# Four heads of tile 0 ahead of tile 1 in the first pass of a decoder step

## The chip, the cores and the metric

The program runs on one core of one Trainium2 chip. The metric is the device time of one execution in microseconds (us). The kernel before takes 4120.9 us, the median of three runs from 4119.53 to 4121.97.

## What is computed

The reference is one step of a decoder of two layers for two groups of requests: a prompt of 512 tokens and 8 samples of 8 tokens, all with 1024 channels. Each layer has a mixer (seven input projections, a short convolution, a spatial gate, three output projections), a cross-attention into 256 memory tokens, and a retrieval over 16384 one-neuron experts. The change touches the last:

```python
q = jnp.einsum('td,de->te', t, w_pq).reshape(T, PEER_HEADS, 2, PEER_HALF)       # 8 heads, 2 halves of 128
s = jnp.einsum('thpk,hpnk->thpn', q, sub_keys)                                  # 128 scores for each half
s1, i1 = lax.top_k(s[:, :, 0], PEER_TOPK)                                       # 16 of 128, each half
s2, i2 = lax.top_k(s[:, :, 1], PEER_TOPK)
top_s, pos = lax.top_k(s1[..., :, None] + s2[..., None, :], PEER_TOPK)          # 16 of the sums: expert indices
a = gelu(einsum('td,ted->te', t, take(peer_u, idx)));  out = einsum('te,ted->td', softmax(top_s) * a, take(peer_v, idx))
```

Every token picks 8 x 16 = 128 experts. For each pick a row of 1024 floats is gathered from peer_u and another from peer_v, so a tile of 128 tokens moves 128 x 2 gathers of 512 KB.

## The kernel before

**Passes and tiles.** Tokens lie in tiles of 128. Passes 0 and 2 run tiles 0 and 1 (256 columns) through layers 1 and 2, passes 1 and 3 run tiles 2, 3 and the samples (320 columns). The dense work of a pass is called its trunk. The expert work of one pass runs beside the trunk of the next one.

**Steps.** The expert work is cut in steps, one for each pick m. GpSimd (POOL) gathers the u row of pick m and then the v row of pick m - 8 (line 981), into two rings of 8 rows. VectorE multiplies the u row with the token and sums it up (a dot product, line 1781). ScalarE turns four dot products into weights (lines 1480 and 1482). The weighted v row is added either by VectorE (line 1797), or by TensorE, as a product with a diagonal matrix that ScalarE makes (line 1498 makes it, line 1049 uses it); the first 40 picks of pass 0 are all TensorE's. So a v row's place in the ring comes free when the sum of the pick 8 before it is done, and a u row's when its dot product is done.

**What sets the order.** Each engine's program is written out in order. Each block of trunk work has a place in steps, from `places`; ahead of its work on a block an engine first does its share of the expert work up to that place (`peer_to`). For pass 0 the places of the heads' scores are a row of eight numbers. PSUM banks are given out in a fixed turn (`plan_jobs`), in the tail of pass 0 by the list `FIRST_TAIL`.

**The tail of pass 0.** The names: ("pq", c) is query block c (128 of the 2048 query channels), of both tiles or of tile 0 alone; ("qb", c) is block c of tile 1 alone; ("sc", h) and ("sb", h) are the scores of head h, of both tiles or tile 0, and of tile 1 alone; ("n", 2, i) is the transposed norm of tile i; ("xo", i) the attention's output. Head h needs blocks 2h and 2h + 1. On TensorE line 1145 is a query block of one tile, line 1076 one of both tiles, line 1154 a score of one tile, line 1391 one of both tiles, line 1065 transposes, line 1132 the attention output. ScalarE empties each of them from PSUM (lines 1520 and 1717).

**Head groups on VectorE.** For tile 0 the choice of the 16 best is made in groups of heads, (0), (1), (2, 3), (4, 5), (6, 7), by `top_group`, each cut in 9 segments. Between two segments VectorE does the dot products up to a step that `head_window` spreads evenly between two places. The indices (line 1913) come at the end of a group; POOL waits for them before the first pick of a head.

**Weights.** The query weights are four loads of 2 MB by SP (line 943), for blocks 0 to 3, 4 to 7, 8 to 11 and 12 to 15, into a ring of two places. A load is issued when the last reader of the one two before is done (`plan_units`). After the last score of pass 0, SP loads the parameters of pass 1 (PAR), for which TensorE waits ahead of its next job; that job's place is step 48, so a long run of sums stands behind it.

Of the kernel before, what the change touches and what calls it, by code (L numbers as in the profile page):

```python
# [129 lines left out]
def groups_by_step(at):  # L130
# [5 lines left out]
              ("pq", 0, 4), ("pq", 1, 5), ("sc", 0, 0), ("xo", 1, 6), ("pq", 2, 2), ("pq", 3, 3), ("sc", 1, 4), ("n", 2, 1, 0),  # L136
              ("qb", 0, 2), ("qb", 1, 3), ("qb", 2, 4), ("qb", 3, 5), ("pq", 4, 0), ("pq", 5, 1), ("sb", 0, 2), ("sb", 1, 3)]
# [111 lines left out]

def places(p):  # L250
# [93 lines left out]
def plan_units(index):  # L344
# [91 lines left out]
def decoder_step(nc, A, O):  # L436
# [20 lines left out]
    with ExitStack() as ctx:  # L457
# [549 lines left out]
        def _(pe):  # L1007
# [131 lines left out]
            def ask_tile(name, i, c):  # L1139

                begin(name)
                if c == 0 and not i:
                    await_unit((0, "pq", 0))
                for k in range(KC):
                    m = pe.matmul(ps[:, BANK[name], 0:P], slot((0, "pq", 0))[:, k, c * P:c * P + P], hT[:, k, i * P:(i + 1) * P],
                                  start=(k == 0), stop=(k == KC - 1))
                end(m)

            def score_tile(name, i, h):
# [3 lines left out]
                for j in range(2):  # L1153
                    m = pe.matmul(ps[:, BANK[name], j * P:(j + 1) * P], qp[h][:, j, i * P:(i + 1) * P], skT[:, 2 * h + j, :],
# [3 lines left out]
            def first_tail(norm_transposes):  # L1158
# [24 lines left out]
                for c in range(2, BLK):  # L1183
                    ask_tile((0, "pq", c), 0, c)
                score_tile((0, "sc", 1), 0, 1)
                norm_transposes(2, 1)
                for c in range(BLK):
                    ask_tile((0, "qb", c), 1, c)
                for c in range(BLK, BLK + 2):
                    project((0, "pq", c), c, hT)  # L1190
                for h in range(2):
                    score_tile((0, "sb", h), 1, h)

            def trunk(p):
# [188 lines left out]
                for h in range(0 if p else 2, PH):  # L1383
                    for c in queries_before(h):
# [18 lines left out]
        def _(act):  # L1403
# [118 lines left out]
            def trunk(p):  # L1522
# [120 lines left out]
                def first_tail():  # L1643
# [28 lines left out]
                    queries("qb", 1, range(BLK))
                    for c in range(BLK, BLK + 2):
                        evac((0, "pq", c), qp[c // 2][:, c % 2, 0:n], pf((0, "pq", c)))
                    for h in range(2):
                        scores("sb", 1, h)
# [32 lines left out]
                for h in range(0 if p else 2, PH):  # L1709
                    for c in queries_before(h):  # L1710
# [640 lines left out]
```

How the kernel before makes its waits and increments, by code:

```python
            def wait(self):  # L717
                self.eng.wait_ge(self.s, self.n)
# [5 lines left out]
        def await_job(eng, name):  # L724
            eng.wait_ge(job_done, JOB[name] + 1)
# [1 line left out]
        def await_evac(eng, name):  # L727
            eng.wait_ge({"act": act_evac, "dve": dve_evac, "row": row_spent}[owner[name]], TURN[name])
# [58 lines left out]
        def await_sum(eng, m):  # L787
            if m in on_pe:
                eng.wait_ge(v_on_pe, pe_turn[m] + 1)
            else:
                eng.wait_ge(v_on_dve, dve_turn[m] + 1)
# [4 lines left out]
        @block.sync  # L796
# [15 lines left out]
            def load_bias(p):  # L812
                if p > 1:
                    sp.wait_ge(u_read, pick_base(p - 2) + 2 * NSEL)
                sp.dma_start(bias_of(p), A["sg_b"][layer_of(p)].rearrange("g t -> (g t)").partition_broadcast(P)).then_inc(bias_in, 16)
# [33 lines left out]
            def store_values(p):  # L850
                l = layer_of(p)
                sp.wait_ge(vn_done, tiles_to(p, 2))
                sp.dma_start(O["new_sg_v_s"][l].rearrange("b l d -> (b l) d"), VT[0:NS, 2, :]).then_inc(vn_out, 16)
                await_evac(sp, (p, "zo"))
                sp.dma_start(O["new_state_conv_p"][l].rearrange("b j d -> (b j) d"), zlo[0:2, :]).then_inc(zlo_out, 16)
                sp.dma_start(O["new_state_conv_s"][l].rearrange("b j d -> (b j) d"),
                             zlo[2:2 + 2 * NSEQ, :]).then_inc(zlo_out, 16)
# [58 lines left out]
                    await_evac(sp, (0, "mx", KC - 1))  # L917
                elif u == apart_units[1]:
                    sp.wait_ge(mem_std, 1)
                elif SEAT[u] >= SLOTS:
```

## Time and profile before

| what | us |
|---|---|
| median of 3 runs | 4120.9 |
| profiled execution, device time | 4117.99 |
| its span in the trace | 4116.1 |
| TensorE busy | 3278.6 (80%) |
| VectorE busy | 2930.2 (71%) |
| GpSimd busy | 2637.2 (64%) |
| ScalarE busy | 1010.8 (25%) |
| all DMA | 1522.37 MB, mean 370 GB/s |

The busy shares are means over the whole span; no engine is full throughout. The gathers are 74.7% of the 16 DMA engines' time in the span, the loads and stores of SP 20.2%. Times in the rows below are counted from the start of the span. A row's duration of matmuls is modelled and overlaps a little with the next row; the difference of two starts is the safer number.

### The profile page before, as it was taken

The numbers are of one execution on the slowest core, as the hardware profiler recorded it, in microseconds if no ns is written. First come the engines' busy times: TensorE is split into PE (matmuls) and PEld (weight loads), VectorE is DVE, ScalarE is ACT, GpSimd is POOL, SyncE is SP. The second block draws the span as 40 slices with busy tenths as digits, with TensorE's granted clock in tenths as the row PEclk, the third lists the DMA queues.
The fourth block names the chain that finished last, engine by engine and source line by source line (L and its number), as shares of the span: only waits on it lengthen the run. The fifth ranks groups of instructions, "written<-read, shape, count | busy, mean of one in ns | idle before, by whom it ended". The sixth has DMA issues, their size and how long they took to land. (4 is left out here: it accounts for less than half of the span.)

```text
span 4116.1 us, 37106 instructions
## 1 busy us (share of the span) xinstructions
PE 3278.6 (80%) x11224; PEld 1945.1 (47%) x11224; DVE 2930.2 (71%) x5930; ACT 1010.8 (25%) x2939; POOL 2637.2 (64%) x2318
## 2 busy tenths in 40 slices
PE   9999989899789788775858769897777967756666
PEld 6876646665545236664344426664544422222211
DVE  2110588987667878787776789997768777676754
ACT  1001331121323321022223421121313322321233
POOL 0000475676567677787677686777757777777775
PEclk9999999999899999887979869898889999988877
DMA  6445799999999999999999989999999999999998
GB/s 223 143 143 194 269 351 381 372 403 406 379 402 408 384 400 405 403 404 407 409 405 401 404 313 401 404 403 406 353 404 405 409 409 409 407 411 410 409 410 334
DMA packets 462382, 1522.37 MB, mean 370 GB/s; under 512 B 41220, under 2 KB 45604, under 8 KB 462184
## 3 DMA queue, kind: packets, MB, share of 16 engines
q0 software_dynamic: 331776, 1208.11, 74.7%
q1 hardware_dynamic: 130408, 311.90, 20.2%
q8 instruction: 91, 1.49, 0.1%
q14 instruction: 107, 0.88, 0.1%
HBM read 1512.62 MB, written 7.23 MB: 369 GB/s over the span
## 5 line engine op out<-in xcount | busy, mean ns | idle before, releaser
L981 POOL DMA_INDIRECT urow<-in_peer_u_dram,idx x1152 | 1330.3, 1155 | 1012.6 <-DVE idx L1913 438.0
L981 POOL DMA_INDIRECT vrow<-in_peer_v_dram,idx x1152 | 1304.7, 1133 | 448.7 <-issue 317.7
L1049 PE MATMUL ps<-vrow,diag 128*128 128x512 f32 (+1 forms) x2068 | 990.2, 693 | 395.2 <-DMA vrow<-in_peer_v_dram,idx 336.0
L1076 PE MATMUL ps<-RH,W 128*128 128x256 f32 (+1 forms) x4544 | 1181.8, 422 | 123.3 <-DMA W<-in_w_in_dram 49.0
L1076 PEld LDWEIGHTS ps<-RH,W 128*128 128x128 f32 x4544 | 896.5, 199 | 415.8 <-issue 91.6
L1781 DVE CUSTOM_DVE_ANT_0 urow<-urow,T 128x1024 f32<-128x1024 f32 x712 | 869.0, 1223 | 213.2 <-DMA urow<-in_peer_u_dram,idx 171.7
L1797 DVE SCALAR_TENSOR_TENSOR X<-vrow,wts,X 128x1024 f32<-128x1024 f32 x590 | 758.7, 1286 | 132.7 <-issue 115.9
L1049 PEld LDWEIGHTS ps<-vrow,diag 128*128 128x128 f32 (+1 forms) x2068 | 333.5, 196 | 1000.7 <-issue 792.8
L1781 DVE CUSTOM_DVE_ANT_0 urow<-urow,ps 128x1024 f32<-128x1024 f32 x376 | 456.2, 1218 | 280.7 <-DMA urow<-in_peer_u_dram,idx 277.7
L1480 ACT ACTIVATE gel<-dots 128x4 f32<-128x4 f32 x288 | 58.9, 205 | 1857.9 <-DVE dots L1781 1834.7
L1076 PE MATMUL ps<-RB,W 128*128 128x256 f32 (+1 forms) x1024 | 253.5, 408 | 10.0 <-DMA W<-in_w_b_out_dram 3.5
L1498 ACT ACTIVATE diag<-ident,wts 128x128 f32<-128x128 f32 (+1 forms) x645 | 224.6, 372 | 129.4 <-PE ps L1049 125.2
L1482 ACT ACTIVATE wts<-gel,gate 128x1 f32<-128x1 f32 x1152 | 245.1, 283 | 9.3
L1076 PEld LDWEIGHTS ps<-RB,W 128*128 128x128 f32 x1024 | 195.2, 191 | 66.3 <-issue 6.5
L1098 PE MATMUL ps<-W,RV 128*128 128x512 f32 (+1 forms) x320 | 133.1, 621 | 51.1 <-DVE RV L2218 51.1
L1098 PE MATMUL ps<-W,RB 128*128 128x512 f32 (+1 forms) x384 | 162.2, 620 | 5.0 <-DVE RB L2141 3.1
L1098 PE MATMUL ps<-W,RH 128*128 128x512 f32 (+1 forms) x320 | 130.6, 605 | 16.5 <-DVE RH L2070 15.5
L1098 PEld LDWEIGHTS ps<-W,RV 128*128 128x128 f32 (+1 forms) x320 | 55.3, 189 | 127.0 <-issue 74.5
L1480 ACT ACT_TABLE_LOAD x76 | 97.5, 1283 | 66.4 <-issue 40.8
L1098 PEld LDWEIGHTS ps<-W,RB 128*128 128x128 f32 (+1 forms) x384 | 67.5, 189 | 97.3 <-issue 92.8
L1520 ACT ACTIVATE RB<-ps 128x256 f32<-128x256 f32 (+2 forms) x130 | 50.6, 417 | 246.6 <-PE ps L1076 218.6
L1781 DVE CUSTOM_DVE_ANT_0 urow<-urow,RV 128x1024 f32<-128x1024 f32 x64 | 78.1, 1224 | 43.6 <-DMA urow<-in_peer_u_dram,idx 41.7
(271 smaller groups left out, 2266.6 us busy)
## 6 DMA issues: line engine op xcount, KB each, us to landing
W<-in_w_in_dram SPq DMA_DIRECT2D x56, 2048.0 KB, 18.9
W<-in_w_pq_dram SPq DMA_DIRECT2D x16, 2048.0 KB, 19.0
urow<-in_peer_u_dram,idx POOLq DMA_INDIRECT x1152, 15.9
vrow<-in_peer_v_dram,idx POOLq DMA_INDIRECT x1152, 16.0
W<-in_w_a_out_dram SPq DMA_DIRECT2D x8, 2048.0 KB, 18.9
W<-in_w_b_out_dram SPq DMA_DIRECT2D x8, 2048.0 KB, 19.1
W<-in_w_mix_o_dram SPq DMA_DIRECT2D x8, 2048.0 KB, 14.1
W<-in_w_xq_dram SPq DMA_DIRECT2D x8, 2048.0 KB, 18.9
```

Source lines behind the costliest of these rows:

```text
L981: return pool.indirect_dma_start(ring[:, slot, :], None, table, bass.IndirectOffsetOnAxis(ap=idx[:, q % TSLOT, e:e + 1], axis=0))
L1049: o = pe.matmul(out, diag[:, pe_turn[m] % NDIAG, 0:rows], vrow[:, m % NV, b * 512:(b + 1) * 512], start=m in pe_first, stop=m in pe_last)
L1076: m = pe.matmul(pf(name), slot(u)[:, k, c % BLK * P:c % BLK * P + P], src[:, k, 0:ncols(name[0] % 2)], start=(k == 0), stop=(k == KC - 1))
L1098: m = pe.matmul(out, src[:, k, i * P:i * P + rows], row_slot((p, kind, n))[:, k % 4, a * 512:(a + 1) * 512], start=(k == 0), stop=(k == KC ...
L1480: ch.link(act.activation(gel[:, :], dots[:, at, :], ACT.Gelu_apprx_tanh))
L1482: w = act.activation(wts[:, at, j:j + 1], gel[:, j:j + 1], ACT.Copy, scale=gate[:, q % TSLOT, e + j:e + j + 1])
L1498: made = act.activation(diag[part, pe_turn[m] % NDIAG, 0:rows], ident[part, part], ACT.Copy, scale=wts[part, m // GRP % WRING, m % GRP:m % ...
L1520: act.activation(out, in_, func).then_inc(act_evac, 1)
L1781: dve.tensor_tensor_reduce(urow[:, m % NU, :], urow[:, m % NU, :], rows, 1.0, 0.0, ALU.mult, ALU.add, dots[:, n % WRING, m % GRP:m % GRP + ...
L1797: dve.scalar_tensor_tensor(out=out, in0=vrow[:, m % NV, :], scalar=wts[:, m // GRP % WRING, m % GRP:m % GRP + 1], in1=base, op0=ALU.mult, ...
```

## The change

Tile 0 now does heads 0 to 3 (query blocks 0 to 7) apart, ahead of tile 1's transposed norm; before it did heads 0 and 1. Tile 1 then does its blocks 0 to 7 and heads 0 to 3 apart. From head 4 on both tiles go together, where that began with head 2. The places of the scores become 0, 0, 0, 0, 13, 18, 24, 29 (from 0, 0, 5, 11, 15, 19, 24, 29), and the window of head 1's choice on VectorE ends at 8 steps, the length of the ring (from 11). The weights of blocks 4 to 7 are now released by tile 1's block 7 (from the joint block 7), and those of blocks 0 to 3, as before, by tile 1's block 3. The head groups of tile 0 stay, and the exponentials of head 1 on ScalarE move ahead of block 8.

```diff
 FIRST_TAIL = [("o", 0, 4), ("o", 1, 5), ("xo", 0, 0), ("o", 2, 2), ("o", 3, 3), ("sk", 0, 4), ("sk", 1, 0), ("n", 2, 0, 2),
-              ("pq", 0, 4), ("pq", 1, 5), ("sc", 0, 0), ("xo", 1, 6), ("pq", 2, 2), ("pq", 3, 3), ("sc", 1, 4), ("n", 2, 1, 0),
...
+              ("pq", 0, 4), ("pq", 1, 5), ("sc", 0, 0), ("xo", 1, 6), ("pq", 2, 2), ("pq", 3, 3), ("pq", 4, 4), ("sc", 1, 5),
...
+APART_HEADS = 4
...
-    for h in range(2, PH):
-        jobs += [(("pq", c), "act", 1, 1) for c in queries_before(h)] + [(("sc", h), "act", 2, 1)]
+    for h in range(APART_HEADS, PH):
+        jobs += [(("pq", c), "act", 1, 1) for c in queries_of(0, h)] + [(("sc", h), "act", 2, 1)]
...
+def queries_of(p, h):
+
+    return ((2 * h, 2 * h + 1) if not p and h == APART_HEADS else ()) + queries_before(h)
...
-        score = {("sc", h): (0, 0, 5, 11, 15, 19, 24, 29)[h] for h in range(PH)}
+        score = {("sc", h): (0, 0, 0, 0, 13, 18, 24, 29)[h] for h in range(PH)}
...
-            if p or a:
+            if p or a >= APART_HEADS // 2:
                 add_block(p, "pq", a)
             else:
-                add(p, "pq", a, "qb", BLK - 1)
+                add(p, "pq", a, "qb", BLK * a + BLK - 1)
...
+            if p == 0:
+                ends[2] = NU
...
-                for c in range(2, BLK):
+                for c in (2, 3, 4):
                     ask_tile((0, "pq", c), 0, c)
                 score_tile((0, "sc", 1), 0, 1)
+                for c in (5, 6):
+                    ask_tile((0, "pq", c), 0, c)
+                score_tile((0, "sc", 2), 0, 2)
+                ask_tile((0, "pq", 7), 0, 7)
+                score_tile((0, "sc", 3), 0, 3)
                 norm_transposes(2, 1)
-                for c in range(BLK):
-                    ask_tile((0, "qb", c), 1, c)
-                for c in range(BLK, BLK + 2):
-                    project((0, "pq", c), c, hT)
-                for h in range(2):
-                    score_tile((0, "sb", h), 1, h)
+                for a in range(APART_HEADS // 2):
+                    for c in range(BLK * a, BLK * a + BLK):
+                        ask_tile((0, "qb", c), 1, c)
+                    for h in range(2 * a, 2 * a + 2):
+                        score_tile((0, "sb", h), 1, h)
```

ScalarE's program is changed in the same way: it empties the blocks in TensorE's new order.

TensorE in the tail of pass 0, from score 1 of tile 0 (line 1154) to the first sums (line 1049), in the kernel before:

```order
L1154 MATMUL ps<-KV,RV 128x128 x2
L1065 MATMUL ps<-ident,T 128x128 x8
L1145 MATMUL ps<-RH,W 128x128 x32
L1076 MATMUL ps<-RH,W 128x256 x16
L1154 MATMUL ps<-KV,RV 128x128 x4
L1076 MATMUL ps<-RH,W 128x256 x16
L1391 MATMUL ps<-KV,RV 128x128 x4
L1076 MATMUL ps<-RH,W 128x256 x16
L1391 MATMUL ps<-KV,RV 128x128 x4
L1049 MATMUL ps<-vrow,diag 128x512 x6
```

The same place in the changed kernel, whose lines 1156, 1165, 1075, 1086, 1406 and 1059 are the former 1145, 1154, 1065, 1076, 1391 and 1049:

```order
L1156 MATMUL ps<-RH,W 128x128 x16
L1165 MATMUL ps<-KV,RV 128x128 x2
L1156 MATMUL ps<-RH,W 128x128 x8
L1165 MATMUL ps<-KV,RV 128x128 x2
L1075 MATMUL ps<-ident,T 128x128 x8
L1156 MATMUL ps<-RH,W 128x128 x32
L1165 MATMUL ps<-KV,RV 128x128 x4
L1156 MATMUL ps<-RH,W 128x128 x32
L1165 MATMUL ps<-KV,RV 128x128 x4
L1086 MATMUL ps<-RH,W 128x256 x32
L1406 MATMUL ps<-KV,RV 128x128 x4
L1059 MATMUL ps<-vrow,diag 128x512 x10
```

Three blocks and two scores of tile 0 have moved ahead of tile 1's transposes (the line with T), the joint blocks 4 to 7 are split, and the first sums stand behind head 4's score, five of them, where three stood behind head 3's.

VectorE at the end of head 1's choice in the kernel before, from the last marking of places (line 1898) to the indices (line 1913); line 1781 is a dot product, and its row "dots" reads the sum out:

```order
L1898 TENSOR_TENSOR RB<-pair,steps_of 128x512
L1781 ISA urow,dots<-urow,T 128x1024
L1781 ISA dots 128x1
L1781 ISA urow,dots<-urow,T 128x1024
L1781 ISA dots 128x1
L1903 TENSOR_TENSOR RB<-RB,i 128x512
L1781 ISA urow,dots<-urow,T 128x1024
L1781 ISA dots 128x1
L1907 TENSOR_TENSOR RB<-RB 128x2x128
```

The same place in the changed kernel (lines 1917, 1800, 1922 and 1926):

```order
L1917 TENSOR_TENSOR RB<-pair,steps_of 128x512
L1800 ISA urow,dots<-urow,T 128x1024
L1800 ISA dots 128x1
L1922 TENSOR_TENSOR RB<-RB,i 128x512
L1800 ISA urow,dots<-urow,T 128x1024
L1800 ISA dots 128x1
L1926 TENSOR_TENSOR RB<-RB 128x2x128
```

One dot product fewer stands between these two segments. Over the whole group ten stood ahead of the indices, and now seven.

ScalarE from the evacuation of tile 1's norm (into RH) to the first diagonals, before:

```order
L1520 ACTIVATE RH<-ps 128x8x128
L1520 ACTIVATE RV<-ps 128x128 x4
L1520 ACTIVATE RV<-ps 128x256 x2
L1520 ACTIVATE KV<-ps 128x256 x2
L1520 ACTIVATE RV<-ps 128x256 x2
L1480 ACT_TABLE_LOAD
L1480 ACTIVATE gel<-dots 128x4
L1482 ACTIVATE wts<-gel,gate 128x1 x4
L1717 ACTIVATE RB<-ps 128x256
L1717 ACTIVATE KV<-ps 128x256
L1520 ACTIVATE RV<-ps 128x256 x2
L1498 ACTIVATE diag<-ident,wts 128x128 x3
```

In the changed kernel (lines 1535, 1433, 1495, 1497 and 1513):

```order
L1535 ACTIVATE RH<-ps 128x8x128
L1535 ACTIVATE RV<-ps 128x128 x4
L1535 ACTIVATE KV<-ps 128x256 x2
L1535 ACTIVATE RV<-ps 128x128 x4
L1535 ACTIVATE KV<-ps 128x256 x2
L1433 ACTIVATE gate,gsum<-tops,gneg 128x16
L1535 ACTIVATE RV<-ps 128x256 x4
L1495 ACT_TABLE_LOAD
L1495 ACTIVATE gel<-dots 128x4
L1497 ACTIVATE wts<-gel,gate 128x1 x4
L1513 ACTIVATE diag<-ident,wts 128x128 x3
```

The table load, the weights of the first picks and the first diagonals now follow the four joint blocks 8 to 11 directly, with no evacuation between the weights and the diagonals.

## Rows read from the trace of the kernel before

**Rows 1.** The page, slices: busy tenths of the DMA engines in 40 equal slices.

```profile
DMA  6445799999999999999999989999999999999998
```

**Rows 2.** Windows: stretch, its length, busy us of PE, PEld, DVE, ACT, POOL, PEclk, DMA, GB/s.

```profile
465.00:470.00 5.00, 3.61 (x11) 3.02 (x12) 0.51 (x1) 0.00 (x0) 1.87 (x2) 0.76 1.03 404
...
480.00:485.00 5.00, 5.00 (x14) 2.34 (x13) 2.69 (x13) 3.89 (x12) 2.66 (x3) 1.00 0.83 290
```

**Rows 3.** Timeline of PE, 418 to 538 us: start, duration, instruction, idle before.

```profile
418.24 3.84 PE L1145 MATMUL ps<-RH,W 128*128 128x128 f32 x32 [1.11 <-ACT RH L1520]
...
432.67 3.73 PE L1145 MATMUL ps<-RH,W 128*128 128x128 f32 x32
436.86 0.68 PE L1154 MATMUL ps<-KV,RV 128*128 128x128 f32 x4 [0.46 <-ACT RV L1520]
437.38 1.06 PE L1065 MATMUL ps<-ident,T 128*128 128x128 f32 x8
440.64 7.41 PE L1145 MATMUL ps<-RH,W 128*128 128x128 f32 x64 [2.20 <-ACT RH L1520]
447.88 7.07 PE L1076 MATMUL ps<-RH,W 128*128 128x256 f32 x32
...
466.39 8.83 PE L1076 MATMUL ps<-RH,W 128*128 128x256 f32 x32 [2.75 <-DMA W<-in_w_pq_dram]
...
479.50 5.39 PE L1049 MATMUL ps<-vrow,diag 128*128 128x512 f32 x12 [3.38 <-ACT diag L1498]
...
499.39 7.07 PE L1076 MATMUL ps<-RH,W 128*128 128x256 f32 x32
506.30 1.05 PE L1391 MATMUL ps<-KV,RV 128*128 128x128 f32 x8
507.19 7.03 PE L1049 MATMUL ps<-vrow,diag 128*128 128x512 f32 x16
...
521.86 8.75 PE L1049 MATMUL ps<-vrow,diag 128*128 128x512 f32 x20
530.44 1.05 PE L1391 MATMUL ps<-KV,RV 128*128 128x128 f32 x8
537.61 0.34 PE L1065 MATMUL ps<-ident,PAR 48*128 48x48 f32 x1 [6.12 <-DMA PAR<-in_conv_w_dram]
```

**Rows 4.** Timeline of ACT, 475 to 542 us.

```profile
475.49 1.28 ACT L1480 ACT_TABLE_LOAD   x1 [12.32 <-DVE gate L1981]
...
477.78 0.36 ACT L1717 ACTIVATE RB<-ps 128x256 f32<-128x256 f32 x1
...
478.84 0.98 ACT L1498 ACTIVATE diag<-ident,wts 128x128 f32<-128x128 f32 x3
...
541.76 0.40 ACT L1498 ACTIVATE diag<-ident,wts 128x128 f32<-128x128 f32 x1 [10.65 <-PE ps L1049]
```

**Rows 5.** Timeline of DVE, 469 to 545 us.

```profile
469.49 1.23 DVE L1781 CUSTOM_DVE_ANT_0 urow<-urow,T 128x1024 f32<-128x1024 f32 x1 [15.53 <-DMA urow<-in_peer_u_dram,idx]
...
473.81 0.17 DVE L1913 SCALAR_TENSOR_TENSOR idx<-RB 128x16 uint32<-128x16 uint16 x1
...
510.14 0.87 DVE L2007 MAX8 m<-RB 128x8 f32<-128x128 f32 x4 [5.18 <-ACT KV L1717]
...
545.02 0.87 DVE L2007 MAX8 m<-RB 128x8 f32<-128x128 f32 x4 [9.45 <-ACT KV L1717]
```

**Rows 6.** Timeline of POOL, 466 to 482 us.

```profile
466.25 0.94 POOL L981 DMA_INDIRECT urow<-in_peer_u_dram,idx  x1 [0.30 <-issue]
474.26 1.67 POOL L981 DMA_INDIRECT urow<-in_peer_u_dram,idx  x1 [7.07 <-DVE idx L1913]
481.73 0.93 POOL L981 DMA_INDIRECT vrow<-in_peer_v_dram,idx  x1 [5.80 <-PE ps L1049]
```

**Rows 7.** Tile W, 440 to 530 us: the four weight loads.

```profile
DMA to landing us min/median/max: 12.0/15.2/19.7
```

**Rows 8.** DMA queues, 470 to 473 us: packets, MB, share of 16 engines.

```profile
q0 software_dynamic: 212, 0.77, 65.1%
q1 hardware_dynamic: 214, 0.44, 38.5%
```

More of the change, by code:

```diff
@@ L1141, in ask_tile @@
                 begin(name)
-                if c == 0 and not i:
-                    await_unit((0, "pq", 0))
+                u = (0, "pq", c // BLK)
+                if c % BLK == 0 and not i:
+                    await_unit(u)
                 for k in range(KC):
-                    m = pe.matmul(ps[:, BANK[name], 0:P], slot((0, "pq", 0))[:, k, c * P:c * P + P], hT[:, k, i * P:(i + 1) * P],
+                    m = pe.matmul(ps[:, BANK[name], 0:P], slot(u)[:, k, c % BLK * P:c % BLK * P + P], hT[:, k, i * P:(i + 1) * P],
                                   start=(k == 0), stop=(k == KC - 1))
@@ L1153, in score_tile @@
                 for j in range(2):
-                    m = pe.matmul(ps[:, BANK[name], j * P:(j + 1) * P], qp[h][:, j, i * P:(i + 1) * P], skT[:, 2 * h + j, :],
+                    m = pe.matmul(ps[:, BANK[name], j * P:(j + 1) * P], qp[h % 3][:, j, i * P:(i + 1) * P], skT[:, 2 * h + j, :],
                                   start=True, stop=True)
@@ L1382, in trunk @@
                     first_tail(norm_transposes)
-                for h in range(0 if p else 2, PH):
-                    for c in queries_before(h):
+                for h in range(0 if p else APART_HEADS, PH):
+                    for c in queries_of(p, h):
                         project((p, "pq", c), c, hT)
@@ L1652, in queries @@
                         for c in some:
-                            evac((0, kind, c), qp[c // 2][:, c % 2, i * P:(i + 1) * P], ps[:, BANK[0, kind, c], 0:P])
+                            evac((0, kind, c), qp[c // 2 % 3][:, c % 2, i * P:(i + 1) * P], ps[:, BANK[0, kind, c], 0:P])
                     def scores(kind, i, h):
@@ L1667, in first_tail @@
                     squares(2, 1)
-                    queries("pq", 0, range(2, BLK))
+                    queries("pq", 0, (2, 3, 4))
                     scores("sc", 0, 1)
                     group_exps(0, 0)
+                    queries("pq", 0, (5, 6))
+                    scores("sc", 0, 2)
+                    queries("pq", 0, (7,))
+                    scores("sc", 0, 3)
                     evac((0, "n", 2, 1), hT[:, :, P:2 * P], chunks(pt((0, "n", 2, 1))))
[L1672 to L1676, printed above, removed]
+                    for a in range(APART_HEADS // 2):
+                        queries("qb", 1, range(BLK * a, BLK * a + BLK))
+                        for h in range(2 * a, 2 * a + 2):
+                            scores("sb", 1, h)
+                    group_exps(0, 1)
                 exps(0, P, (p, "s", 0))
@@ L1708, in trunk @@
                     evac((p, "n", 2, i), hT[:, :, i * P:i * P + rows], chunks(pt((p, "n", 2, i)))[:, :, 0:rows])
-                for h in range(0 if p else 2, PH):
-                    for c in queries_before(h):
+                for h in range(0 if p else APART_HEADS, PH):
+                    for c in queries_of(p, h):
                         evac((p, "pq", c), qp[c // 2 % 3][:, c % 2, 0:n], pf((p, "pq", c)))
```

1 line of the change is left out of this document (removed), and 3 rows, old and new, of the table FIRST_TAIL.

## The prediction

> **What bounds the kernel now.** I read three views in this order: the page's slices, to see which resource is full; the windows around the change, to see where it is not; then the timelines of the five queues from 430 to 545 us, to find the chain that runs through the changed place. The slices show the DMA engines full from the sixth slice (about 515 us) to the end, with a few dips [rows 1]. From there on the kernel moves a fixed number of bytes, so a delay ahead of it that every engine shares reaches the end whole, and so does a gain. The changed place lies just before, between 432 us, where tile 0's last attention block ends, and 545 us. There the DMA is neither empty nor always full: 0.83 of its time at 480 to 485 us [rows 2].
>
> What sets the time there is not the share but one chain, and the reader should find it in the timelines. The last score of the pass (head 7) leaves TensorE by 531.3 (530.44 [rows 3] plus 0.89, the start-to-start length of a two-tile score, 506.30 to 507.19). Its completion lets SP load the next pass's parameters; TensorE waits 6.12 for them and then starts the big run of expert sums at 537.88 behind the transpose at 537.61 [rows 3]. ScalarE, which must make diagonals for these sums before it may empty head 7's score, stands 10.65 waiting for TensorE; VectorE gets the score at 545.02 after 9.45 idle [rows 4, 5]. At that point both programs have the same program position: VectorE at step 29, sixteen sums done, POOL held at the gather that needs the seventeenth. So I take this as the meeting point: the difference in time is the difference in when TensorE ends head 7's score.
>
> **The change part by part, as a walk along TensorE.** Prices: a query block of one tile is 1.81 (four blocks, 440.64 to 447.88), of both tiles 3.455 (two blocks, 499.39 to 506.30), a score of one tile 0.45 (half of 0.89), a sum 1.72 (five, 521.86 to 530.44) [rows 3].
>
> *Query blocks 4 to 7 split by tile.* Eight blocks of 1.81 are 14.5, where four of 3.455 were 13.8: +0.7, all on the chain since TensorE is the engine that runs here. The scores cost the same in pieces.
>
> *Head 1 to 3 of tile 0 ahead of tile 1.* From 432.67: three blocks 5.43, score 1 0.45, blocks 5 and 6 3.62, score 2 0.45, block 7 1.81. Score 3 then needs block 7 emptied just before, so the 0.46 wait that score 1 had [rows 3] moves to score 3. With that and the score 0.45 it is 445.3; the transposes of tile 1's norm 1.06 give 446.4. Before, TensorE then stood 2.20 for ScalarE, which was busy with head 0's exponential; now that one is long past, and the wait is the 1.11 of the same step of tile 0 [rows 3]: -1.1. Tile 1's blocks 0 to 3 start at 447.5 and end at 454.75, where they ended at 447.88: 6.9 later.
>
> *The third weight block.* This is the largest term. SP may load it (query blocks 8 to 11) only when tile 1's block 3 has left the buffer. Before, the last reader ended at 447.88 and TensorE began on the new weights at 466.39, having waited 2.75 [rows 3]: 18.5 from the last reader to the first use. Now the last reader is done at 454.75, and what TensorE has left to do without it is only two scores 0.9, blocks 4 to 7 of tile 1 7.24, two scores 0.9: until 463.8. With the same 18.5 the weights are there at 473.3: a wait of 9.5, +6.7 on before. Bounds: the loads of this stretch took 12.0 to 19.7 from issue to landing [rows 7], which gives waits of 3.2 to 10.9. I take the row of the very same load, since much the same gathers are queued beside it.
>
> The DMA row bears on this. In 3 us of full sharing the gather queue moved 212 packets and the weight queue 214 [rows 8], equal counts for unequal bytes. The Trainium skill, DMA: Bandwidth & Descriptors, section on queues, rings and completion order, says that an engine takes turns between the queues packet by packet; the trace agrees. Worked out from the rows alone, 0.44 MB in 214 packets makes a load of 2 MB some 1020 packets, at 71 per us 14.4, where I take 18.5 with its start and its end; the sum below would fall by 4.1. That is the second rival.
>
> *TensorE's clock behind the wait.* After its 2.75 wait the first 32 block instructions took 8.83 where 32 take 7.07 at full clock [rows 3], and the granted clock there was 0.76 [rows 2]: 1.76 lost. I take the same 1.76 behind the longer wait (nothing new); if the mean of 0.76 held over all 13.8 of work it would be 4.4, or 2.6 more.
>
> *Wait for the first diagonals.* Before, TensorE waited 3.38 at 479.50, after head 3's score; ScalarE's table load began at 475.49 and its first diagonal at 478.84, with evacuations from 477.78 on, 1.06, in between [rows 3, 4]. Now no sums stand before head 4's score. Blocks 8 to 11 13.82 and 1.76 from 473.3 give 488.9, the score 489.8; ScalarE, free by then, needs 3.35 - 1.06 = 2.3 plus the 0.66 from diagonal to sum, behind the evacuation that ends about 489.1: 492.1. The wait is 2.3: -1.1. What this needs (head 0's gate, twelve dot products) is ready, since VectorE reaches it earlier (below).
>
> *The rest of the chain.* Five sums 8.6, two blocks and a score 7.80, five sums 8.6, 7.80, six sums 10.3, score 0.9: 492.1 becomes 536.1. The sums are the same sixteen as before, in 5, 5, 6 instead of 3, 4, 4, 5. Against 531.3: **+4.8**. By terms: 0.7 - 1.1 + 6.7 - 1.1 is 5.2, less 0.4 of rounding at the scores.
>
> *VectorE and POOL.* Head 1's choice had to pass step 9, and with it the ninth gathered row; VectorE stood 15.53 for that row at 469.49 and gave the indices at 473.81 [rows 5]. The change ends this window at 8 steps, so seven dot products lie ahead of the indices, not ten, and their rows had all landed by then: without the 15.53 and three dot products of 1.23 the indices come some 18 earlier. That buys little. POOL is busy with queued gathers till 467.2 (466.25 and 0.94) and can issue one more in place of 474.26 (7 earlier); the next is a value gather that waits for the first sum. That sum moves from 479.50 to 492.1, so POOL's 5.80 wait at 481.73 grows to some 25 and the value gather goes out near 494 [rows 6]. The DMA, which now runs dry near 482, stays largely empty for 11 us. I price this at nothing at the meeting point, because from 494 to 541 the missing sixteen steps of gathers are issued in three bursts at POOL's own pace of 1.24 each, as before. If that cover fails, it is the third rival. VectorE starts heads 4 and 5 after head 5's score and its two diagonals, near 512 instead of 510.14; it took till 535.6 for them (545.02 less 9.45), 25.4, so it is done near 537, well ahead of 550 [rows 5]. SP's later loads fall at or before their places and stay off the chain.
>
> **The sum.** The profiled execution took 4117.99 for a span of 4116.1, 2.9 under the median 4120.9. With +4.8 it would be 4122.8, and the median 4125.7. Differences under 0.2% (8.2 us) I count as no change, about what can be told apart here. The term's own bounds (wait 3.2 to 10.9, clock 0 to 2.6 more) give -1.5 to +8.8: 4119 to 4130.
>
> **The rivals.**
> 1. *The earlier indices pay.* For it: VectorE's 15.53 wait is the longest in the stretch, and POOL's gather at 474.26 moves to 467.3. Against it: VectorE has 9.45 of idle time at 545 which has nothing to do with indices. If it paid in full: -7 to -18, 4103 to 4114. Chance 0.10.
> 2. *The weights come in 14.4 packet turns.* Then the wait is 5.4, the sum +0.7: 4121.6. The equal packet counts speak for it, the very same load's 18.5 against. Chance 0.2.
> 3. *Slower: the dry value ring pays.* The place is POOL's value gather behind the first sum, its price the 12.6 by which that sum is later, and it decides if the DMA, asked to move the same bytes in 47 us instead of 60, still has a queue when the parameters are asked for at 536. Then the parameters, and all behind, come later: +12.6, 4133.5. For it: the DMA was already at 0.83 to 1.03 there. Against: two weight loads fall into the dry time. Chance 0.16.
> 4. *The shifted bank turns of pass 1.* The first pass ends on another PSUM bank, so the later jobs of the second pass sit two banks on. TensorE waits there are spread and none of the rows prices one: within 3 either way. It widens the range. Chance that it decides: 0.05.
>
> My forecast has 0.49. The range 4112 to 4134 leaves out the far part of rival 1 and a tail above rival 3. Faster by over 0.2% (under 4112.7): most of rival 1 and some of 4, 0.10. Slower by over 0.2% (over 4129.1): rival 3 and the upper end of my own, 0.20. Within: 0.70.
>
> **What would show it.** In the changed kernel TensorE should wait 9 (5 by rival 2) for the weights of w_pq near 464 to 473; its first sum should start near 492 with POOL's longest wait, about 25, ending there; head 1's indices should come near 456; VectorE should start its last group near 550. If that start is earlier than 545, or if it is near 550 and the end has not moved, I am wrong: the meeting point does not set the time. If it is past 555, rival 3 holds.

## The result, and the profile after

The changed kernel takes 4128.54 us (median of 36 runs, 4123.59 to 4133.95), the kernel before in the same comparison 4121.7 (36 runs, 4117.75 to 4128.87). The ratio is 1.0016, with a 95% interval of 1.0011 to 1.0021: 6.8 us slower, between 4.5 and 8.7. That is inside the band of 0.2% that the prediction counts as no change, with the end of the interval just outside it. The profiled execution took 4128.01 for a span of 4125.1.

The page's slices are read first, for the question of which resource is full. Columns are tenths of the DMA engines' time in 40 equal slices.

```profile
DMA  6445699999999999999999989999999999999998
```

Only one digit differs from [rows 1], the fifth slice (412 to 515 us) reading 6 for 7. It is the slice that holds most of the changed stretch. The rest of the program is as full of transfers as before, to the tenth that a digit can show. Next, the windows of the changed stretch, with the columns of [rows 2]:

```profile
470.00:475.00 5.00, 1.48 (x4) 1.24 (x5) 4.93 (x22) 0.00 (x0) 0.94 (x1) 0.50 1.04 404
475.00:480.00 5.00, 5.00 (x16) 4.06 (x15) 4.83 (x19) 0.09 (x1) 0.00 (x0) 0.61 1.03 401
480.00:485.00 5.00, 5.00 (x25) 4.41 (x24) 4.75 (x18) 0.68 (x2) 0.00 (x0) 1.00 0.93 360
485.00:490.00 5.00, 5.00 (x25) 4.41 (x24) 3.64 (x6) 0.38 (x1) 0.00 (x0) 1.00 0.03 11
490.00:495.00 5.00, 2.38 (x13) 1.58 (x12) 1.78 (x4) 4.60 (x16) 0.00 (x0) 1.00 0.71 247
```

Two things are new. TensorE's granted clock is 0.50 and then 0.61 at 470 to 480, where its lowest before was 0.76, and from 485 to 490 the DMA engines do next to nothing (0.03, 11 GB/s). The reason for both is in TensorE's timeline, start, duration, instruction, idle before:

```profile
447.56 7.41 PE L1156 MATMUL ps<-RH,W 128*128 128x128 f32 x64 [1.11 <-ACT RH L1535]
...
473.52 16.71 PE L1086 MATMUL ps<-RH,W 128*128 128x256 f32 x64 [9.12 <-DMA W<-in_w_pq_dram]
490.07 1.05 PE L1406 MATMUL ps<-KV,RV 128*128 128x128 f32 x8
493.74 8.82 PE L1059 MATMUL ps<-vrow,diag 128*128 128x512 f32 x20 [2.62 <-ACT diag L1513]
...
536.88 1.05 PE L1406 MATMUL ps<-KV,RV 128*128 128x128 f32 x8
543.93 0.34 PE L1075 MATMUL ps<-ident,PAR 48*128 48x48 f32 x1 [6.00 <-DMA PAR<-in_conv_w_dram]
```

The wait for the weights of query blocks 8 to 11 has grown from 2.75 [rows 3] to 9.12. The first sum starts at 493.74 instead of 479.50, and head 7's score at 536.88 instead of 530.44, 6.4 later. The wait for the next pass's parameters is the old one, 6.00 for 6.12. GpSimd and VectorE show the two ends of this. The value gather behind the first sum:

```profile
495.97 0.94 POOL L991 DMA_INDIRECT vrow<-in_peer_v_dram,idx  x1 [23.09 <-PE ps L1059]
```

VectorE: head 1's indices, a dot product behind a wait for its gathered row, one behind a wait for which the row names no releaser, the two next waits, and the last head group:

```profile
455.43 0.17 DVE L1932 SCALAR_TENSOR_TENSOR idx<-RB 128x16 uint32<-128x16 uint16 x1
...
469.94 1.23 DVE L1800 CUSTOM_DVE_ANT_0 urow<-urow,T 128x1024 f32<-128x1024 f32 x1 [10.95 <-DMA urow<-in_peer_u_dram,idx]
...
493.18 1.23 DVE L1800 CUSTOM_DVE_ANT_0 urow<-urow,T 128x1024 f32<-128x1024 f32 x1 [4.51 <-issue]
...
502.56 1.23 DVE L1800 CUSTOM_DVE_ANT_0 urow<-urow,T 128x1024 f32<-128x1024 f32 x1 [6.70 <-DMA urow<-in_peer_u_dram,idx]
...
514.87 0.87 DVE L2026 MAX8 m<-RB 128x8 f32<-128x128 f32 x4 [10.79 <-ACT KV L1736]
...
550.44 0.87 DVE L2026 MAX8 m<-RB 128x8 f32<-128x128 f32 x4 [6.26 <-ACT KV L1736]
```

The indices came 18.4 earlier (455.43 for 473.81 [rows 5]). But the long wait for a gathered row is still there behind them, 10.95 where it was 15.53, and it ends at 469.94 where it ended at 469.49: the earlier indices brought no row sooner. VectorE then stood 4.51, 6.70 and 10.79 more. Its last group starts 5.4 later than before.

The same loss can be read in bytes. One window over the whole stretch, first of the kernel before, then of the changed one:

```profile
430.00:550.00 120.00, 105.10 (x451) 75.06 (x450) 77.38 (x274) 39.89 (x119) 68.39 (x64) 0.96 0.93 339
```

```profile
430.00:550.00 120.00, 100.67 (x502) 75.28 (x501) 72.16 (x248) 35.11 (x111) 64.98 (x59) 0.93 0.86 316
```

23 GB/s less over 120 us are 2.8 MB, and at the 404 GB/s of the full windows these are 6.8 us. The total of 1522.37 MB is the same in both kernels, so after this stretch the changed kernel has that much more left to move. The figure gives the size and not the microsecond: it compares one execution with one, and a window that ends at 600 gives 7.6 us (323 for 341 GB/s), one that ends at 700 gives 5.3 (345 for 353).

### The profile page after: what moved, and what is told of

It is laid out like the page before. It is cut to its first block and busy times, and to the rows that moved or that the text cites. A ratio compares the mean times of both kernels' runs of the same rounds, so it can differ in the third digit from the quotient of the medians.

```text
span 4125.1 us, 37234 instructions
## 1 busy us (share of the span) xinstructions
PE 3262.0 (79%) x11288; PEld 1941.9 (47%) x11288; DVE 2930.4 (71%) x5930; ACT 1009.5 (24%) x2941; POOL 2635.8 (64%) x2318
## 2 busy tenths in 40 slices
DMA packets 462382, 1522.37 MB, mean 369 GB/s; under 512 B 41220, under 2 KB 45604, under 8 KB 462184
## 5 line engine op out<-in xcount | busy, mean ns | idle before, releaser
L1059 PE MATMUL ps<-vrow,diag 128*128 128x512 f32 (+1 forms) x2068 | 978.0, 686 | 411.3 <-DMA vrow<-in_peer_v_dram,idx 356.5
L1086 PE MATMUL ps<-RH,W 128*128 128x320 f32 (+1 forms) x4480 | 1154.6, 420 | 116.2 <-DMA W<-in_w_in_dram 37.2
L1086 PEld LDWEIGHTS ps<-RH,W 128*128 128x128 f32 x4480 | 876.8, 197 | 400.6 <-issue 87.8
L1086 PE MATMUL ps<-RB,W 128*128 128x256 f32 (+1 forms) x1024 | 262.3, 418 | 27.2 <-DMA W<-in_w_b_out_dram 10.5
L1535 ACT ACTIVATE RV<-ps 128x320 f32<-128x320 f32 (+4 forms) x114 | 48.6, 437 | 259.3 <-PE ps L1086 197.4
L1535 ACT ACTIVATE RB<-ps 128x256 f32<-128x256 f32 (+3 forms) x132 | 51.2, 417 | 239.2 <-PE ps L1086 212.4
## 6 DMA issues: line engine op xcount, KB each, us to landing
W<-in_w_b_out_dram SPq DMA_DIRECT2D x8, 2048.0 KB, 19.7
```

The costliest lines, as they stand in the source:

```text
L1059: o = pe.matmul(out, diag[:, pe_turn[m] % NDIAG, 0:rows], vrow[:, m % NV, b * 512:(b + 1) * 512], start=m in pe_first, stop=m in pe_last)
L1086: m = pe.matmul(pf(name), slot(u)[:, k, c % BLK * P:c % BLK * P + P], src[:, k, 0:ncols(name[0] % 2)], start=(k == 0), stop=(k == KC - 1))
L1535: act.activation(out, in_, func).then_inc(act_evac, 1)
```

## The experiments

All ran against the kernel before on the same chip, its medians being 4122.0 (E1, E4, E5, E6), 4123.4 (E2, E3, E7, E8) and 4124.2 (E9, E10). "Last group" is the start of VectorE's last head group of pass 0, the meeting point of the prediction. Four of the profiles begin the stretch late: TensorE's first block of tile 0 starts at 435.2 in E2 and E4, at 435.3 in E9 and at 434.5 in E6, for 432.67 before. All shifts are given less the difference in this start, which is 0.3 or less in the others. The profiled executions of E4 and E9 are the slowest of theirs (4124.85 and 4123.4 us), so their rows show the order and the waits better than the gain.

| run | ratio (95%) | in us | last group | shift |
|---|---|---|---|---|
| changed kernel | 1.0016 (1.0011 to 1.0021) | +6.6 | 550.44 | +5.4 |
| E1 third load released early | 0.9995 (0.9986 to 1.0004) | -2.1 | 544.67 | 0 |
| E8 only the release late | 1.0015 (1.0006 to 1.0024) | +6.2 | 552.20 | +7.1 |
| E2 only the window | 0.9992 (0.9983 to 1.0001) | -3.3 | 544.19 | -3.3 |
| E3 only the sums late | 1.0003 (0.9994 to 1.0012) | +1.2 | 545.90 | +1.1 |
| E4 sums in the wait | 0.9986 (0.9977 to 0.9995) | -5.8 | 544.23 | -3.3 |
| E7 window and sums early | 0.9992 (0.9983 to 1.0001) | -3.3 | 541.29 | -3.6 |
| E5 other bank turn | 1.0014 (1.0005 to 1.0023) | +5.8 | 551.80 | +7.0 |
| E6 two blocks twice | 1.0019 (1.0010 to 1.0029) | +7.8 | 556.79 | +9.9 |
| E10 parameters early | 0.9993 (0.9984 to 1.0002) | -2.9 | 536.71 | -8.5 |
| E9 parameters early, and E7 | 0.9979 (0.9969 to 0.9989) | -8.7 | 536.84 | -10.8 |

("In us" is the ratio less one, times 4121.7. The half width of an interval of an experiment is about 4 us.)

**E1, the changed kernel with the third load released early.** Tile 1's blocks 0 to 3 stand ahead of tile 0's 4 to 7. Everything else of the change stays: the split blocks, the window, the places of the sums. TensorE's program, and ScalarE's in the same way:

```diff
-                for c in (2, 3, 4):
+                for c in (2, 3):
                     ask_tile((0, "pq", c), 0, c)
                 score_tile((0, "sc", 1), 0, 1)
-                for c in (5, 6):
+                norm_transposes(2, 1)
+                for c in range(BLK):
+                    ask_tile((0, "qb", c), 1, c)
+                for c in (4, 5):
                     ask_tile((0, "pq", c), 0, c)
                 score_tile((0, "sc", 2), 0, 2)
...
-                norm_transposes(2, 1)
```

> The changed kernel, with tile 1's query blocks 0 to 3 moved ahead of tile 0's blocks 4 to 7, so that the third weight load is released at 448 us as in the kernel before, while heads 2 and 3 stay split by tile and the first sums stay behind head 4. Theory (the late release of the weights is the loss, and the time is set by when TensorE ends head 7's score): TensorE waits about 1 us for the weights at 466, no clock is lost behind it, the first sum starts near 484, head 7's score ends near 528, 3 to 4 us ahead of the kernel before, and so does the time: ratio 0.999. Rival (the late first sum and the dry value ring are the loss): the first sum is 4 us later than before, ratio 1.001. Rival (the split itself costs): still 1.0016.

TensorE's timeline of E1 in the same stretch:

```profile
467.78 13.98 PE L1086 MATMUL ps<-RH,W 128*128 128x256 f32 x64
481.59 1.05 PE L1410 MATMUL ps<-KV,RV 128*128 128x128 f32 x8
485.27 10.24 PE L1059 MATMUL ps<-vrow,diag 128*128 128x512 f32 x20 [2.62 <-ACT diag L1517]
...
529.83 1.05 PE L1410 MATMUL ps<-KV,RV 128*128 128x128 f32 x8
```

No wait stands ahead of the joint blocks, and they take 13.98 where they took 16.71. The loss is gone: 0.9995, and the interval lies wholly below that of the changed kernel. So the place of tile 1's first four blocks is what made it slower. My 0.999 was too good. The five sums took 10.24 where five take 8.75 in the row of E8 below, with TensorE's granted clock at 0.69 from 485 to 490, and the score of head 7 gained 0.6 on the kernel before instead of the several us I had counted on. E1 also speaks against rival 3, which expected 1.001 for a first sum 4 us late: it came 5.8 late, and 1.001 lies outside the interval. It is a weak sign, since E1 has the window's gain in it too (E2 below).

**E8, the kernel before with only the release late.** The weights of blocks 0 to 3 are released by head 1's score of tile 1 instead of tile 1's block 3.

```diff
-                add(p, "pq", a, "qb", BLK - 1)
+                add(p, "pq", a, "sb", 1)
```

> The kernel before, with the third weight load (query blocks 8 to 11) released not by tile 1's block 3 but by tile 1's score of head 1, 7.8 us later; no engine's program moves but SP's wait. This is the changed kernel's largest term by itself. Theory: TensorE's wait for the weights grows from 2.75 to 10.6, head 7's score ends 7.8 us later and the time is 7.8 us more: ratio 1.0019. Rival (the wait is covered, since the gathers and VectorE set the time): ratio 1.0000 to 1.0005.

TensorE's timeline of E8:

```profile
475.85 9.84 PE L1076 MATMUL ps<-RH,W 128*128 128x256 f32 x32 [12.12 <-ACT KV L1717]
485.53 1.05 PE L1391 MATMUL ps<-KV,RV 128*128 128x128 f32 x8
486.66 5.39 PE L1049 MATMUL ps<-vrow,diag 128*128 128x512 f32 x12
...
529.02 8.75 PE L1049 MATMUL ps<-vrow,diag 128*128 128x512 f32 x20
537.60 1.05 PE L1391 MATMUL ps<-KV,RV 128*128 128x128 f32 x8
```

The row names ScalarE as the releaser, but what TensorE stood for is the load: SP issued it at 456.0, it landed 19.7 later, at 475.7, and the blocks start at 475.85. The evacuation that the row names did end just before, at 475.82. But TensorE's program is that of the kernel before, where the same blocks started at 466.39 and this evacuation came only at 478.05, so they don't need it. A later release, with no change in the order of any engine's work, makes a loss of the size of the whole change (2.5 to 9.9 by its interval). The wait grew to 12.12, where I had expected 10.6. Its terms add up. The wait is +9.4 (12.12 less 2.75), the blocks behind it +1.0 (9.84 less 8.83), the wait for the first diagonals is gone, -3.3 (1.13 from the start of the score to the first sum, 485.53 to 486.66, where it was 4.44, 475.06 to 479.50). That is +7.1, and head 7's score is 7.2 later.

**E2, the kernel before with only the window.**

```diff
+            if p == 0:
+                ends[2] = NU
```

> The kernel before, with the window of head 1's choice on VectorE ended at 8 steps instead of 11, and nothing else. Head 1's indices come near 456 instead of 473.8, and POOL can issue one gather some 4 to 7 us earlier. Theory: the time is set on TensorE by head 7's score, which does not move: ratio 1.0000, within noise. Rival (the earlier indices pay): 7 us or more faster, ratio 0.998. A small gain of 0 to 1 us fits the theory, since ScalarE may start on the first weights without waiting for head 0's gate.

TensorE and ScalarE of E2:

```profile
469.21 8.83 PE L1078 MATMUL ps<-RH,W 128*128 128x256 f32 x32 [3.04 <-DMA W<-in_w_pq_dram]
477.88 1.05 PE L1393 MATMUL ps<-KV,RV 128*128 128x128 f32 x8
479.01 5.39 PE L1051 MATMUL ps<-vrow,diag 128*128 128x512 f32 x12
```

```profile
465.73 1.28 ACT L1482 ACT_TABLE_LOAD   x1
...
478.36 0.97 ACT L1500 ACTIVATE diag<-ident,wts 128x128 f32<-128x128 f32 x3
```

This is a part that I had not priced by itself. In the kernel before, ScalarE starts the table load at 475.49 after 12.32 of waiting for head 0's gate [rows 4], and that gate stood behind VectorE's 15.53 wait for a row [rows 5]. With the shorter window the load starts at 465.73, ten us earlier, the weights are made before TensorE needs them, and the 3.38 wait for diagonals is gone. The last group is 3.3 earlier, and the ratio is 3.3 us under 1, though its interval just reaches 1, so the expected 1.0000 is not excluded: the gain is shown in the profile and likely, not shown, at the end.

**E3, the kernel before with the window and the changed places of the sums.** Five sums before head 5 instead of three before head 4; tiles and releases as before.

```diff
-        score = {("sc", h): (0, 0, 5, 11, 15, 19, 24, 29)[h] for h in range(PH)}
+        score = {("sc", h): (0, 0, 0, 0, 13, 18, 24, 29)[h] for h in range(PH)}
...
+            if p == 0:
+                ends[2] = NU
```

> The kernel before in its order of blocks and scores, with the changed kernel's places (first sums behind head 4's score, 5, 5 and 6 of them) and its window of 8 steps. Nothing is split further and the weights are released as before; only the sums are later. Theory: TensorE does the same work, its wait for diagonals is 2.6 instead of 3.4, head 7's score ends at 530.4 against 531.3: ratio 0.9998. Rival (the dry value ring pays): the first sum is 7 us later and POOL's wait for it grows from 5.8 to some 15 us; the time grows by up to 7 us, ratio 1.0017.

TensorE and GpSimd of E3:

```profile
483.69 1.05 PE L1393 MATMUL ps<-KV,RV 128*128 128x128 f32 x8
487.37 10.52 PE L1051 MATMUL ps<-vrow,diag 128*128 128x512 f32 x20 [2.62 <-ACT diag L1500]
```

```profile
490.66 1.69 POOL L983 DMA_INDIRECT vrow<-in_peer_v_dram,idx  x1 [7.96 <-PE ps L1051]
```

Here the first sum comes 7.9 later than before, and the DMA has its dry stretch, but the end moves by 1.2 only (-2.5 to +4.9), and the last group by 1.1. So a first sum that is 7.9 later does not carry 7.9 to the end, as rival 3 would have it. The test is milder than the changed kernel, though: the value gather behind the first sum is 8.9 later than before, where it is 14.2 later there, and the slackest window here, 480 to 485 us, still has 192 GB/s, where the changed kernel had 11. Against E2 the late sums cost some 4.4 at the meeting point, of which the diagonal wait is 2.6 and the slow clock behind it 1.8 (10.52 for 8.75). My 0.9998 had left that clock out; it lies inside the interval all the same.

**E4, the changed kernel with three sums put into the wait.** The places of the scores are those of before from head 4 on, and tile 1's head 3 has place 11, so that three sums stand between tile 1's blocks and the joint ones.

```diff
-        score = {("sc", h): (0, 0, 0, 0, 13, 18, 24, 29)[h] for h in range(PH)}
+        score = {("sc", h): (0, 0, 0, 0, 15, 19, 24, 29)[h] for h in range(PH)}
+        score[("sb", 3)] = 11
```

> The changed kernel, with three of the sums moved into TensorE's wait for the third weight load: the place of tile 1's score of head 3 is 11 and the later ones are 15, 19, 24, 29 as before. Theory: the weights still come at 473.5, but 5.2 us of sums and the 2.6 us wait for diagonals now lie inside the wait, and TensorE stays at full clock behind it; head 7's score ends near 527, some 10 us ahead of the changed kernel and 4 ahead of the kernel before: ratio 0.999, 4117.5 us. The rival of the dry value ring expects more, since the first sum starts near 467, 12 ahead of the kernel before: 4109, ratio 0.997. If the wait as such is the loss, whatever fills it, the ratio stays 1.0016.

TensorE and GpSimd of E4:

```profile
435.19 2.06 PE L1157 MATMUL ps<-RH,W 128*128 128x128 f32 x17
...
469.74 7.08 PE L1060 MATMUL ps<-vrow,diag 128*128 128x512 f32 x12 [2.81 <-ACT diag L1514]
476.67 13.98 PE L1087 MATMUL ps<-RH,W 128*128 128x256 f32 x64
...
529.29 1.05 PE L1407 MATMUL ps<-KV,RV 128*128 128x128 f32 x8
```

```profile
475.39 0.94 POOL L992 DMA_INDIRECT vrow<-in_peer_v_dram,idx  x1 [0.30 <-PE ps L1060]
```

The load is as late as in the changed kernel (18.3 from issue to landing, at 475.9), but TensorE fills the time with sums, has full clock for the joint blocks (13.98), and frees value rows 20 us earlier. 0.9986, with an interval below 1: this version of the change beats both kernels.

**E7, the kernel before with the window and three sums moved one head forward.**

```diff
-        score = {("sc", h): (0, 0, 5, 11, 15, 19, 24, 29)[h] for h in range(PH)}
+        score = {("sc", h): (0, 0, 11, 11, 15, 19, 24, 29)[h] for h in range(PH)}
...
+            if p == 0:
+                ends[2] = NU
```

> The kernel before with the window of 8 steps and head 2's score at place 11 instead of 5, so that the first three sums stand behind head 2's score, in TensorE's wait for the third weight load, instead of behind head 3's. Theory: the waits of 2.75 for weights and 3.38 for diagonals fall together into one of 2.8, the clock is not lost behind it; head 7's score ends near 526, 5 us ahead of the kernel before: ratio 0.9988, 4116.6 us. If the wait for the weights is not what matters, ratio 1.0000.

TensorE's timeline of E7:

```profile
466.14 7.08 PE L1051 MATMUL ps<-vrow,diag 128*128 128x512 f32 x12 [2.62 <-ACT diag L1500]
473.06 7.07 PE L1078 MATMUL ps<-RH,W 128*128 128x256 f32 x32
```

The same remedy without the tile split. The wait for the weights is gone (473.06 follows the sums at once), a wait of 2.62 for diagonals stands in its place, with three sums in 7.08 behind it for the 5.39 of [rows 3], and the last group gains 3.6. Its ratio is that of E2, so moving the sums adds nothing that can be told from the window alone.

**E5, the changed kernel with another bank turn.** The last two scores of tile 1 take PSUM banks 2 and 3 instead of 0 and 1.

```diff
-              ("qb", 4, 2), ("qb", 5, 3), ("qb", 6, 5), ("qb", 7, 4), ("sb", 2, 0), ("sb", 3, 1)]
+              ("qb", 4, 2), ("qb", 5, 3), ("qb", 6, 5), ("qb", 7, 4), ("sb", 2, 2), ("sb", 3, 3)]
```

> The changed kernel with two PSUM banks of the tail's list exchanged (heads 2 and 3 of tile 1 in banks 2 and 3), so that all jobs of the second pass sit in the banks that they have in the kernel before. The changed kernel starts its last head group 5.4 us later than before, yet the medians differ by 6.8. Theory: the rest is spread of the executions, so this kernel is as the changed one, ratio 1.0016, within 0.0005. Rival (the shifted banks cost the rest): 1.5 to 3 us faster than the changed kernel, ratio 1.0010.

1.0014 beside 1.0016: no effect is to be seen, and one of under 4 us is not excluded. Rival 4 stays open at that size.

**E6, the kernel before with query blocks 14 and 15 computed twice.** The first of the two results is overwritten; 6.9 us of TensorE time more between two places ahead of the meeting point.

```diff
-                for k in range(KC):
+                for k in [*range(KC if name in ((0, "pq", 14), (0, "pq", 15)) else 0), *range(KC)]:
```

> The kernel before, with the last two query blocks of the first pass (14 and 15) computed twice into the same bank: 16 more products of two blocks' size, 6.9 us more on TensorE ahead of head 6's score, and no other change. Theory (the meeting point sets the time, and what TensorE is late there reaches the end whole): head 7's score ends 6.9 us later and the time is 6.9 us more: ratio 1.0017. Rival (the chain has slack there, or the DMA catches up later): 0 to 3 us more, ratio below 1.0008.

TensorE's timeline of E6, a place ahead of the edit and the doubled blocks:

```profile
481.48 7.84 PE L1049 MATMUL ps<-vrow,diag 128*128 128x512 f32 x12 [5.59 <-ACT diag L1498]
...
518.50 13.97 PE L1076 MATMUL ps<-RH,W 128*128 128x256 f32 x64
```

The end is 7.8 later (4.1 to 12.0) for 6.9 added. This is the calibration of the meeting point: delay there reaches the end in about full size, and the rival's 0 to 3 is excluded. The profile shows more, +9.9 at the last group, since in this one execution TensorE also waited 5.59 for diagonals and its three sums took 7.84; those belong to this execution and not to the edit, which lies behind them.

**E10, the kernel before with pass 1's parameters loaded behind head 5's score.** They were loaded behind the last score.

```diff
-                load_early(p)
+                if p != 1:
+                    load_early(p)
...
+                if p == 1:
+                    asides.append(((0, "sc", 5), load_early, (1,)))
```

> The kernel before, with the second pass's four PAR loads issued behind head 5's score instead of behind head 7's, so that TensorE needn't wait for them. Everything up to head 7's score stays. Theory (the time is what the chain head 7's score, PAR, first sums, head 7's evacuation, VectorE's last group takes): TensorE's 6.12 wait goes, VectorE's last group starts near 539 instead of 545, since VectorE is done with heads 4 and 5 at 535.6, and the time falls by 6: ratio 0.9985. Rival (behind 531 the gathers set the time, since the DMA is full there): ratio 0.9995 or more.

VectorE's last group and a dot product after it, then sums on TensorE, then the long window:

```profile
536.71 0.87 DVE L2010 MAX8 m<-RB 128x8 f32<-128x128 f32 x4 [0.93 <-ACT KV L1720]
...
560.86 1.22 DVE L1784 CUSTOM_DVE_ANT_0 urow<-urow,T 128x1024 f32<-128x1024 f32 x1 [1.88 <-DMA urow<-in_peer_u_dram,idx]
```

```profile
551.01 1.96 PE L1052 MATMUL ps<-vrow,diag 128*128 128x512 f32 x4 [0.82 <-DMA vrow<-in_peer_v_dram,idx]
...
562.89 5.37 PE L1052 MATMUL ps<-vrow,diag 128*128 128x512 f32 x8 [1.90 <-DMA vrow<-in_peer_v_dram,idx]
```

```profile
430.00:550.00 120.00, 110.43 (x464) 77.91 (x463) 84.41 (x298) 42.72 (x127) 71.86 (x66) 0.97 0.93 341
```

The 6.12 wait is gone, and the last group is 8.5 earlier, but only 2.9 arrive at the end. Sums and dot products now wait for rows that have not landed, and the window over 430 to 550 has 341 GB/s for 339: 2 GB/s over 120 us, 0.2 MB, is all that was moved sooner by then, 0.6 us of full transfer. To 600 us it is 1.4 MB (349 GB/s for 341), and to 700 us 0.3 MB (354 for 353): most of the lead was lost again on the way. So an earlier last group is not sure to arrive. My 0.9985 was missed, though the interval just holds it; 8.5 us, the whole shift of the last group, lies outside.

**E9, both.** E7's edit and E10's together.

```diff
-        score = {("sc", h): (0, 0, 5, 11, 15, 19, 24, 29)[h] for h in range(PH)}
+        score = {("sc", h): (0, 0, 11, 11, 15, 19, 24, 29)[h] for h in range(PH)}
...
+                if p == 1:
+                    asides.append(((0, "sc", 5), load_early, (1,)))
```

> Two of the gains together on the kernel before: the window of 8 steps with the first three sums behind head 2's score (which put VectorE's last group 3.6 us ahead), and the early PAR loads. Theory: the gains add on the same chain, VectorE's last group starts near 535, 9.7 us ahead of the kernel before: ratio 0.9976. Rival (one of them uses up the slack of the other, VectorE's heads 4 and 5 or POOL's gathers end last): ratio 0.9985.

0.9979 (0.9969 to 0.9989), median 4116.14: the fastest kernel run here, 15 us under the changed one by the two ratios. It is more than its parts, 3.3 and 2.9, add up to, but the intervals of about 4 us on each allow a plain sum too. Its last group is 10.8 earlier and the end 8.7 (4.5 to 12.8), so here nearly all of a gain may have arrived, though its window over 430 to 550 has no more bytes than E10's, 341 GB/s. Why E9 should keep more than E10 these runs do not show.

## Why the prediction was right, and where it was off

The forecast was 4125.7 and the measured median 4128.54, 2.8 more. The kernel before came out 0.8 above the 4120.9 that the sum stood on; the other 2.0 are in the change itself, +6.8 for +4.8.

*The walk along TensorE.* Four query blocks of tile 0, 4 to 7, went ahead of tile 1's transposes, and not three as the text on the change counts them; the walk has all four. Up to the weights it holds: tile 1's blocks start at 447.56 (predicted 447.5) and the joint blocks at 473.52 (473.3), after a wait of 9.12 (9.5). The step from last reader to first use, taken from the row of the same load at 18.5, was right (454.81 to 473.52 is 18.7), and rival 2's 14.4 was not, though its premise is: from 470 to 473 the gather queue moved 217 packets and the weight queue 214. The Trainium skill, DMA: Bandwidth & Descriptors, section on queues, rings and completion order, has the turns packet by packet, and the trace agrees; the equal counts alone do not give the time of a load, which had 4 us more in it. The prediction put these 4 us down to its start and its end, and the trace of the kernel before bears that out. SP issued the load at 448.12, and up to 450 its queue moved 1 packet. From 460 to 463 it moved 209 packets and the gather queue 218, from 463 to 466 only 77 beside 297. An estimate from these rows is about 2 us at either end.

*The clock behind the wait.* This is the term that was mis-sized. I took the 1.76 of the wait of 2.75. Behind 9.12 of idle time the granted clock was at 0.50, the lower level, 1.2 GHz, and still 0.61 in the next window; the blocks took 16.71 where E1's, with no wait, took 13.98: 2.7. That is 1.0 more, well inside the upper bound of 2.6 that I had set on it. E8 gives the same sign with a wait of 12.12: 32 block instructions took 9.84, for 8.83 before and 7.07 at full clock.

*The first diagonals.* The wait was 2.62 for a predicted 2.3, which makes the term -0.8 for -1.1, and the first sum came at 493.74 for 492.1. From there to the end of head 7's score the prediction had 44.0, and the rows have 44.0 (493.74 to 536.88 plus 0.89).

*The meeting point.* Head 7's score is 6.4 later (predicted 4.8: the 1.0 of the clock, 0.5 around the diagonals, 0.2 in the wait), VectorE's last group 5.4 later. The us between them lies between the transpose and that group, 6.5 (543.93 to 550.44) where it was 7.4 (537.61 to 545.02). It is spread: E5, the same program but for two banks, has its transpose at 543.98, then 7.8, and a shift of 7.0. Nine of the ten experiments have their end within 3 us of the shift of this group, and E6 shows that an added delay arrives in about its size. E10 is the exception, for gains: 8.5 earlier gave 2.9, and at most 6.6. So the rule "so does a gain", in the first paragraph of the prediction, fails in E10. E7 (3.3 for 3.6) and E9 (8.7 for 10.8) do not speak against it.

*What I priced together and E2 took apart.* The diagonal wait was entered as 3.38 less 2.3, one term of -1.1. It hides two things. The window ends that wait by itself (E2, -3.3), and the late sums bring a new one, in E3 with a slow clock behind it (+4.4 against E2), in the changed kernel without (2.62, then five sums in 8.82). The net of the old wait and the new one was priced about rightly. What I had not seen is that the window alone ends the old one, so that without the late sums there would be none. Had I followed ScalarE's 12.32 for the gate back to VectorE's 15.53 in [rows 4, 5], I would have seen that one line of the change was a gain on this chain, and the rest a larger loss.

*The rivals.* The earlier indices paid nothing as such (E3 has them at 454.17 and is not faster); where they helped, in E2, it was through the gate. Rival 2 falls by the 9.12 wait. Rival 3, the dry value ring, had its signs (the 23.09 wait for a predicted 25, and 0.03 of DMA from 485 to 490), but not its price. The first sum came 14.2 later, and the end 6.8, at most 8.7; the parameters' wait did not grow, 6.00; and a milder dry spell is at +1.2 in E3. Rival 4 was not seen in E5.

*What stays open.* The profile accounts for 5.4 at the last group and for 5.3 to 7.6 in missing bytes, by where the window ends, the median for 6.8 with an interval of 4.5 to 8.7. The 5.4 is one execution; E5's profile has 7.0 in its place, so the difference of 1.4 needs no cause of its own. What decides how much of a gain arrives (E10 against E9) is open. So is the size of each single gain under 4 us, E2's against E7's above all.

## What to carry to other kernels

When a block of work is moved ahead of another, look for the buffer whose last reader moves back with the other one: here the load behind it, 18.5 us long, went from 2.75 us late to 9.12 us late, and undid whatever the order was meant to give. If the order must stay, put into the gap work that needs no new load (E4), and before counting a gain whole, look at what waits next (in E10 rows that had not landed). Follow a wait back through every engine to its first cause: a wait of TensorE for ScalarE was a wait of VectorE for a gathered row, and one number took it away (E2).

## What the runs showed of the hardware

- A wait of TensorE can cost more than its length, and not in proportion. Behind 9.12 us the next 64 block instructions lost 2.7, behind 2.75 the next 32 lost 1.76, both with the granted clock below 1.00 in the windows there. Behind 2.34 in E6 the same 32 took 7.14 and lost next to nothing, behind 2.21 in E3 they took 8.83.
- A wait of 2.62 for diagonals was followed by five sums in 8.82 in the changed kernel, in 10.24 in E1 and in 10.52 in E3, where 8.75 is usual. A wait of 3.38 in the kernel before was followed by three sums in 5.39 [rows 3], one of 2.62 in E7 by three in 7.08. The Trainium skill, TensorE: Matmul & The Clock Gate, part 1, says that the activity window of the clock gate is free-running and does not reset when a kernel starts. That would make the cost of a short wait a matter of when it falls, and the traces agree as far as these numbers go.
- The row of a long wait can name the wrong engine when two things end together. E8's 12.12 is put down to ScalarE, whose evacuation ended at 475.82, while the weights, issued at 456.0 and landed at 475.7, are what the blocks at 475.85 needed.
